# A two-layer hybrid decoder step on eight cores: the sample's key, value and query projections use the prompt's weight tiles, and its caches get four buffers

## The diff under test

The sample's projections now run in unit 5, on the last prompt unit's (`kvq` of unit 7) own weight tiles, each right after the prompt's last use of the tile; before, three tiles of their own were loaded for them. The residual's load and norm move ahead of that, the squares, norms and the rows for the K/V outputs (`sqn`, `sks`, `skt`) go into unit 5's down projection. The residual `sRl` and its transposes move into the room of the state-space coefficients, which are no longer read in layer 1; `qraw` shares a buffer with `sbn`, so that `sbn` is loaded once the queries are normalized, and no longer after `y_stored1`. The caches have four buffers in place of two: four pairs are loaded ahead, and each later pair three pairs ahead. The rest is waits that follow from the moved buffers; a table that names ScalarE's steps is left out below.

```diff
--- before.py
+++ after.py
@@ -205,9 +205,11 @@
         self.identb = sb("identb", [128, 128], BF16)
         self.swapf = sb("swapf", [128, 128], F32)
         self.swapb = sb("swapb", [128, 128], BF16)
+        coefs = self.top
         self.A1r, self.A3r, self.A3B, self.A4r, self.A4B, self.A1B = [sb(n, [128, NG], F32) for n in ("A1r", "A3r", "A3B", "A4r", "A4B", "A1B")]
         self.rho, self.C64, self.nS64, self.Er, self.nEi = [sb(n, [128, NG], F32) for n in ("rho", "C64", "nS64", "Er", "nEi")]
         self.Dv = sb("Dv", [128, D], F32)
+        coefs_end = self.top
         self.gcol = sb("gcol", [128, 4, 8], F32)
         self.epsT = sb("epsT", [128, 1], F32)
         self.mhalf = sb("mhalf", [128, 4], F32)
@@ -376,35 +378,40 @@
         self.OTt = sb("OTt", [128, 8, 512], BF16)
 
         self.top = kv_end - 16384
-        self.sRl = sb("sRl", [64, D], F32)
-        self.sHNl = sb("sHNl", [64, D], BF16)
-        self.sXk, self.sXq = [sb(n, [128, 8, 64], BF16) for n in ("sXk", "sXq")]
         self.skvf = sb("skvf", [64, 512], F32)
+        q_top = self.top
+        self.qraw = sb("qraw", [64, D], F32)
+        self.top = q_top
+        self.sbn = sb("sbn", [64, 4, 256], F32)
         self.sQb = sb("sQb", [64, 2, 4, 2, 64], BF16)
         self.sKb = sb("sKb", [64, 256], BF16)
         self.VPn = sb("VPn", [64, 4, 2, 64], BF16)
         self.KTn = sb("KTn", [128, 2, 64], BF16)
         self.sbc = sb("sbc", [128, 64], F32)
-        self.qss = sb("qss", [64, 20], F32)
         self.onesb = sb("onesb", [128, 128], BF16)
-        self.Vcb = [sb("Vcb", [128, 2, 256], BF16)]
+        self.qsq = sb("qsq", [64, D], F32)
         assert self.top <= kv_end
         self.top = qb_top
-        self.Vcb.append(sb("Vcb", [128, 2, 256], BF16))
-        self.qraw = self.HNt[0:64, 0:2, :].rearrange("p r d -> p (r d)").bitcast(F32)
-        self.qsq = self.HNt[0:64, 2:4, :].rearrange("p r d -> p (r d)").bitcast(F32)
+        self.Vcb = [sb("Vcb", [128, 2, 256], BF16) for i in range(2)]
+        self.top = coefs
+        self.sRl = sb("sRl", [64, D], F32)
+        self.sXk, self.sXq = [sb(n, [128, 8, 64], BF16) for n in ("sXk", "sXq")]
+        self.qss = sb("qss", [64, 20], F32)
+        assert self.top <= coefs_end
         self.scfn = self.HNt[0:64, 2, :].bitcast(F32)
 
         self.top = mark + 16384
-        self.sbn = sb("sbn", [64, 4, 256], F32)
         self.exn = sb("exn", [64, 4, 256], BF16)
         self.QTs2 = sb("QTs2", [128, 2, 256], BF16)
         shh = self.top
-        self.Kcb = [sb("Kcb", [128, 2, 256], BF16) for i in range(2)]
+        self.Kcb = [sb("Kcb", [128, 2, 256], BF16) for i in range(4)]
+        self.Vcb += [sb("Vcb", [128, 2, 256], BF16) for i in range(2)]
         self.VPc = [sb("VPc", [128, 2, 4, 2, 64], BF16) for i in range(2)]
         self.KTc = [sb("KTc", [128, 2, 2, 128], BF16) for i in range(2)]
         self.OTs = sb("OTs", [128, 8, 64], BF16)
         assert self.top <= mark + 2 * 16384
+        self.top = kf_top
+        self.sHNl = sb("sHNl", [64, D], BF16)
         self.top = kf_top
         self.sscf = [sb("sscf", [128, 2, 64], F32) for i in range(2)]
         self.exc = [sb("exc", [128, 2, 64], BF16) for i in range(2)]
@@ -788,21 +795,27 @@
                 first.insert(0, ("yst", u - 1))
             if u in (1, 2, 3, 4):
                 first = self.merge(first, [("skb", 2 * u - 2), ("skb", 2 * u - 1)])
+            if u == 5:
+                first = [("sld",)] + first[:-10] + [("sn", 1)] + first[-10:] + [("stx", 1)]
             if u == 6:
                 first = self.slip(first, self.sample_scores())
             if u == 7:
                 self.spread_tiles(P, up(1, u), first, 4, lambda k: ("sup", 1, k))
             else:
                 spread(up(1, u), first)
-            if u + 2 < 8:
+            if u == 5:
+                for s in kvq(7):
+                    P.append(s)
+                    P.extend({("kvq", 7, 3): [("skv",)], ("kvq", 7, 7): [("sq", 0)], ("kvq", 7, 11): [("sq", 1)]}.get(s, []))
+            elif u + 2 < 8:
                 P.extend(kvq(u + 2))
             second = self.attend(range(4 * u + 7, 4 * u + 8), (4 * u + 4, 4 * u + 8)) if u + 1 < 8 else []
             if u in (1, 5):
                 second.append(("kst", u + 2))
             if u == 5:
-                second = second + [("sld",), ("sn", 1), ("stx", 1)]
+                second = second[:4] + [("sqn",), ("sks",)] + second[4:] + [("skt",)]
             if u == 6:
-                second = self.slip(second, self.sample_cache())
+                second = self.slip(second, self.sample_cache(range(4, 8)))
             if u == 7:
                 self.spread_tiles(P, down(1, u, 0), second, 4, lambda k: ("sdn", 1, 0, k))
             else:
@@ -850,13 +863,12 @@
 
     def sample_scores(self):
 
-        return [("sbl",), ("skv",), ("skc", 0), ("skc", 1), ("sq", 0), ("sq", 1), ("sqn",), ("sks",), ("skk", 0), ("skt",), ("sqt",), ("skk", 1), ("snw", 0), ("snw", 1), ("ssc", 0), ("ssc", 1),
-                ("ssv", 0), ("skc", 2), ("skk", 2), ("ssc", 2), ("ssv", 1), ("skc", 3), ("skk", 3), ("ssc", 3), ("ssv", 2), ("skc", 4)]
-
-    def sample_cache(self):
+        return [("sbl",)] + [("skc", p) for p in range(4)] + [("",)] * 4 + [("sqt",), ("snw", 0), ("snw", 1)] + self.sample_cache(range(4))
+
+    def sample_cache(self, pairs):
         S = []
-        for p in range(4, 9):
-            S += ([("skk", p), ("ssc", p)] if p < 8 else []) + [("ssv", p - 1)] + ([("skc", p + 1)] if p < 7 else [])
+        for p in pairs:
+            S += [("skk", p), ("ssc", p)] + ([("skc", p + 3)] if 1 <= p < 5 else []) + ([("ssv", p - 1)] if p else []) + ([("ssv", p)] if p == 7 else [])
         return S
 
     def tables(self, g):
@@ -948,7 +960,7 @@
         tile = {"up": lambda l, u, ft: [("up", l, u, ft // 4)], "down": lambda l, u, dh, t, r: [("down", l, u, dh, t)],
                 "glu": lambda u, i: [("glu", u, i // 4)], "kvq": lambda u, i: [("kvq", u, i // 4)], "o": lambda u, i: [("o", u, i // 4)]}
         tile.update({"sgl": lambda j: [("glu", 0, j)], "sup": lambda l, k: [("up", l, (2, 7)[l], k)], "sdn": lambda l, dh, t: [("down", l, (2, 7)[l], dh, t)],
-                     "skv": lambda: [("kvq", "s", 0)], "sq": lambda j: [("kvq", "s", 1 + j)], "so": lambda j: [("o", 7, j)]})
+                     "skv": lambda: [("kvq", 7, 0)], "sq": lambda j: [("kvq", 7, 1 + j)], "so": lambda j: [("o", 7, j)]})
         self.wtiles, self.closing_step = [], {}
         number, final = {}, {}
         for i, s in enumerate(P):
...
@@ -1574,6 +1586,7 @@
             if u % 4 == 3 and i == 3:
                 if u > 3:
                     w.wait_ge(*S["kb_stored"].at(u - 4))
+                    w.wait_ge(*S["sn_turned"].at((1,)))
                 e.copy(out=m.Vf[:], in_=v).then_inc(*S["v_copied"].up((u, i)))
         nh = 4 if i < 4 else 8
         if u or i:
@@ -2179,6 +2192,7 @@
             w.wait_ge(*S["n_turned"].at((0, 1, 3)))
         elif k == 1:
             w.wait_ge(*S["s_r_loaded"].at("all"))
+            w.wait_ge(*S["kb_stored"].at(3))
         else:
             w.wait_ge(*S["so_added"].at((1,)))
             w.wait_ge(*S["sn_turned"].at((1,)))
@@ -2263,10 +2277,8 @@
 
     def sp_sld(self, e, w):
         m, S = self.m, self.S
-        w.wait_ge(*S["kvq_made"].at((7, 11)))
         w.wait_ge(*S["s_r_stored"].at("all"))
         e.dma_start(out=m.sRl[:], in_=m.sX).then_inc(*S["s_r_loaded"].dma("all"))
-        e.dma_start(out=m.sbc[:], in_=m.c_sbc.rearrange("p h t -> p (h t)")).then_inc(*S["s_bc_loaded"].dma("all"))
 
     def sp_skb(self, e, w, i):
         m, S = self.m, self.S
@@ -2275,7 +2287,8 @@
 
     def sp_sbl(self, e, w):
         m, S = self.m, self.S
-        w.wait_ge(*S["y_stored1"].at(5))
+        e.dma_start(out=m.sbc[:], in_=m.c_sbc.rearrange("p h t -> p (h t)")).then_inc(*S["s_bc_loaded"].dma("all"))
+        w.wait_ge(*S["sq_normed"].at("all"))
         e.dma_start(out=m.sbn[:], in_=m.c_sbn.rearrange("p k b l t -> p k (b l t)")).then_inc(*S["s_bn_loaded"].dma("all"))
 
     def pool_sbl(self, e, w):
@@ -2295,13 +2308,8 @@
     def dve_skv(self, e, w, b, before, ns):
         m, S = self.m, self.S
         w.wait_ge(*S["skv_made"].at(()))
+        w.wait_ge(*S["kvq_made"].at((7, 3)))
         e.tensor_copy(out=m.skvf[:], in_=m.banks[b][0:64, 0:512]).then_inc(*S["skv_out"].up(()))
-
-    def act_skv(self, e, w, b, before, ns):
-        m, S = self.m, self.S
-        w.wait_ge(*S["skv_out"].at(()))
-        w.wait_ge(*S["n_turned"].at((1, 6, 3)))
-        e.activation(out=m.qsq[:, 0:256], in_=m.skvf[:, 0:256], func=AF.Square).then_inc(*S["skv_sq"].up("k"))
 
     def pe_sq(self, e, w, j, b, before, ns):
         m, S = self.m, self.S
@@ -2313,22 +2321,16 @@
 
     def dve_sq(self, e, w, j, b, before, ns):
         m, S = self.m, self.S
-        if j == 0:
-            w.wait_ge(*S["skv_sq"].at("k"))
-            w.wait_ge(*S["sn_scaled"].at(1))
```

(49 more changed lines are left out.)

## The program it belongs to

```python
# prompt: 16 sequences x 2048 tokens; sample: 128 sequences x 4 new tokens; D_MODEL 1024, 16 query heads and 4 K/V heads of 64, window 128
def _trunk(x, h0_re, h0_im, cache_k, cache_v, ...):
    for layer in range(2):
        hn = rmsnorm(x, norm_mix[layer])
        if layer == 0:
            y, hr, hi = s5_mixer(hn, ...)
        else:
            q = rmsnorm((hn @ w_q[b]).reshape(bsz, length, N_HEADS, HEAD_DIM), q_norm[b])
            if is_prompt:
                o = banded_prompt_attention(q, k_all, v_all, attn_sinks[b])
            else:
                o = window_cache_attention(q, k_all, v_all, attn_sinks[b])
            y = o.reshape(bsz, length, N_HEADS * HEAD_DIM) @ w_o[b]
        x = x + y
        x = x + jnp.square(jax.nn.relu(rmsnorm(x, norm_ffn[layer]) @ w_up[layer])) @ w_down[layer]
        if layer == 0:
            k, v = jnp.split(rmsnorm(x, kv_norm) @ w_kv, 2, axis=-1)
            k_sh = rmsnorm(k.reshape(bsz, length, 4, 64), k_norm)
            v_sh = v.reshape(bsz, length, 4, 64)
            # sample: k_all = cache_k then k_sh, v_all likewise; the last 128 rows are outputs
    return x, ...
```

## The kernel as it stood

| | us |
|---|---|
| median of 3 runs | 3171.67 (3168.18 to 3175.3) |
| the profiled execution's own time | 3164.73 |
| its span, slowest core | 3163.1 |
| spans of the eight cores | 3135.8 to 3163.1 |
| TensorE busy in it | 2815.1 (89%) |
| mean granted TensorE clock of the cores | 0.955 to 0.960 of full |

### One profiled run, no edit

How to read it: one execution, slowest core, us unless ns; L and a number is a source line. 1 busy time by engine, 2 the same in 40 slices (tenths; PEclk the granted TensorE clock), 3 DMA queues, 4 the chain that set the end, 5 groups by cost and what they waited for, 6 DMA issues and landing times.

```text
span 3163.1 us, 48676 instructions; the slowest of 8 cores (3135.8 to 3163.1 us)
## 1 busy us (share of the span) xinstructions
PE 2815.1 (89%) x16771; PEld 1416.3 (45%) x16771; DVE 1225.9 (39%) x2184; ACT 1099.8 (35%) x2041; POOL 1006.1 (32%) x1144
## 2 busy tenths in 40 slices
PE   2576599779999889999989899999999999987999
PEld 2464245334444445444434344444444444433453
DVE  4686146424343343410125444444444444432301
ACT  3433332332313332312144462626252535333120
POOL 2343363625525262614140120304040404024040
PEclk9787799989999999999999999999999999998999
DMA  9999487769768797755453434545453545353344
GB/s 142 161 141 177 134 240 222 197 191 244 201 186 226 215 242 201 226 160 199 167 185 142 160 132 150 181 136 196 143 196 137 193 140 187 129 169 94 100 134 137
DMA packets 170603, 546.68 MB, mean 173 GB/s; under 512 B 25244, under 2 KB 93116, under 8 KB 127804
## 3 DMA queue, kind: packets, MB, share of 16 engines
q1 hardware_dynamic: 114476, 498.21, 49.7%
q0 software_dynamic: 51152, 45.09, 11.7%
q10 hardware_dynamic: 4736, 0.26, 0.2%
HBM read 539.26 MB, written 96.14 MB: 201 GB/s over the span
## 4 chain that ended last, share of the span: by engine, by line
PE 76%; DMA 10%; DVE 4%; issue 3%; ACT 3%; POOL 2%; SPq 2%; DVEq 0%; ACTq 0%; POOLq 0%
PE bank L1322 26%; PE bank L1312 24%; PE bank L1332 6%; PE bank L1343 5%; PE bank L1353 4%; DMA W<-wup 3%; DMA xst<-xp 3%; PE bank L1381 1%; PE bank L1303 1%; DMA trb<-sTr 1%; PE bank L2247 1%; PE bank L1393 1%; PE bank L1251 1%; ACT HN L1479 1%; PE bank L1213 1%
## 5 line engine op out<-in xcount | busy, mean ns | idle before, releaser
L1312 PE MATMUL bank<-XT,W 128*128 128x512 bf16 x4096 | 957.4, 387 | 72.4 <-DMA W<-wup 25.7
L1322 PE MATMUL bank<-W,Hh 128*128 128x512 bf16 x4096 | 942.1, 383 | 3.6 <-DVE Otok L1821 3.3
L1935 POOL TENSOR_TENSOR Hh<-Hh 128x512 bf16<-128x512 bf16 x512 | 551.2, 1080 | 762.9 <-ACT Hh L1550 760.3
L1312 PEld LDWEIGHTS bank<-XT,W 128*128 128x128 bf16 x4096 | 390.8, 99 | 530.8 <-issue 127.3
L1322 PEld LDWEIGHTS bank<-W,Hh 128*128 128x128 bf16 x4096 | 388.9, 98 | 451.6 <-issue 35.5
L1550 ACT ACTIVATE Hh<-bank 128x512 bf16<-128x512 f32 x512 | 306.2, 598 | 701.6 <-PE bank L1312 699.9
L1805 DVE TENSOR_TENSOR scf<-bank,bias 128x512 f32<-128x512 f32 x248 | 160.3, 685 | 302.4 <-PE bank L1381 297.0
L1332 PE MATMUL bank<-W,XTg 128*128 128x512 bf16 x1024 | 231.5, 388 | 22.2 <-DVE HNt L1750 19.3
L1609 ACT ACTIVATE exb<-scf 128x512 bf16<-128x512 f32 x248 | 152.1, 628 | 242.4 <-DVE scf L1805 174.1
L1852 POOL TENSOR_SCALAR rstd<-ssq 128x4 f32<-128x4 f32 x24 | 5.5, 228 | 602.1 <-ACT HNt L1535 601.3
L1332 PEld LDWEIGHTS bank<-W,XTg 128*128 128x128 bf16 x1024 | 101.3, 100 | 149.6 <-issue 35.9
(11 more groups left out here) (366 smaller groups left out, 3023.3 us busy)
## 6 DMA issues: line engine op xcount, KB each, us to landing
W<-wup SPq DMA_DIRECT2D x128, 1024.0 KB, 6.7
W<-wdn SPq DMA_DIRECT2D x128, 1024.0 KB, 5.5
W<-wglu SPq DMA_DIRECT2D x32, 1024.0 KB, 7.3
W<-wkvq SPq DMA_DIRECT2D x27, 1024.0 KB, 5.0
wyb<-sWy SPq DMA_DIRECT2D x48, 384.0 KB, 9.0
wup<-w_up POOLq DMA_DIRECT2D x16, 1024.0 KB, 23.8
wdn<-w_down POOLq DMA_DIRECT2D x16, 1024.0 KB, 27.2
R<-xp SPq DMA_DIRECT2D x8, 2048.0 KB, 18.8
```

The costliest lines, as they stand in the source:

```text
L1312: ins = e.matmul(m.banks[b][:, 0:512], lhsT=W[:, kt, (ft % 4) * 128:(ft % 4 + 1) * 128], rhs=m.XT[:, kt, :], start=(kt == 0), stop=(kt == 7))
L1322: ins = e.matmul(m.banks[b][:, 0:512], lhsT=m.Hh[:, ft, r * 128:(r + 1) * 128], rhs=W[:, f, :], start=(ft == 0), stop=(ft == 31))
L1935: e.tensor_tensor(out=m.Hh[:, ft, :], in0=m.Hh[:, ft, :], in1=m.Hh[:, ft, :], op=ALU.mult).then_inc(*S["squared"].up((l, u, ft)))
```

## Expected

The prediction took TensorE to bound the kernel: 24.6 us of removed waits plus 14 us of recovered clock, minus 5 us for the normalization, made 33.6 us less, 3138 us, with a range of 3118 to 3160.

## Timing with the edit

Change in run time: -1.3%.

The changed kernel takes 0.987 of the time of the kernel before (95% interval 0.984 to 0.990), which is 41 us less on 3171.67 us (31 to 52). The profiled executions took 3128.5 us against 3164.73. Two of the four timed executions of the changed kernel (3267.69 and 3420.74 us) ran with a lower granted clock on whole dies and stand in no comparison here.

A forecast was written before the change was run, and what follows sets the result against it.

The forecast's parts named there:

- Where TensorE bounds the kernel: Layer 1, prompt unit 6: TensorE idled 33 of 193 us between 2797 and 2990 us, at mean clock 0.86.
- The weight waits (11.3 us): Sample's projections in unit 6: TensorE's waits of 6.0 and 5.3 us for weight tiles should vanish.
- the cache waits (13.3 us): Sample's attention in unit 6: with four buffers instead of a one-pair lead, 13.3 us of TensorE waiting should vanish.
- Why the weight waits were there: Query weight reloads stood in SyncE's queue behind the bias load, held by the output store from 2799.33 to 2810.3 us.
- The clock (14 us back): Unit 6: lower clock cost about 22 us of TensorE's busy time; 14 us should return, small cache matmuls remaining.
- The normalization's cost (5 us allowed where it now stands): Unit 5: VectorE and ScalarE alternate while attention also needs them; 5 us allowed as added cost.
- The way to the slower side: GpSimd's late squares and copies delay the down projection, clock stays low, attention stalls: about 3182 us; chance of slower 0.05.

## Review

### Why the prediction was right, and which step of it was wrong

**The outcome.** The forecast was 3138 us (3118 to 3160), a gain of 33.6 us. The measured ratio is 0.987 (0.984 to 0.990), a gain of 41 us, to about 3130 us. The main cause: in the stretch between the output projections of the last two prompt units TensorE no longer waits for memory and gets its clock back. The stretch went from 218.2 to 175.3 us (means of eight cores), and the rest of the kernel added 4.1. Two things do it. Loading the sample's caches three pairs ahead is worth 18.0 us: with the old lead of one pair put back the stretch took 193.3 us. Taking the sample's projections, with their normalization, out of the next unit's up projection, where two of the three stood inside the use of a weight tile, is worth about 24: with them put back there the stretch took 204.7 us, 29.4 more, of which about 5.5 are the projections' own matmuls, which then leave the unit they had moved to. The other 24 are 17.2 us of idle time (9.6 of it waits for weights, about 4 waits for ScalarE beside the normalization, the rest mostly waits for the transposed keys) and about 7 of clock. The two overlap by 4.5 us (18.0 + 29.4 against 42.9).

**Where TensorE bounds the kernel: right.** Before, it idled 33.0 us in the stretch at a mean clock of 0.90; after, 6.0 us at 0.97.

**The weight waits (11.3 us) and the cache waits (13.3 us) vanish: right in size.** After the change no wait for either is left in the stretch, and TensorE's idle time fell by 27.0 us against the 24.6 forecast; a wait of 3.3 us for the prompt attention's results from VectorE went too, which the forecast did not have.

**Why the weight waits were there: wrong in the main.** The prediction took them to come from SyncE's queue, held for 11 us by the store of the unit's output with the reloads of the query weights behind it, and from the reloads. The reloads do not make them: with three tiles reloaded for the projections in the new kernel, in the unit where they now stand, that stretch stayed at 57.5 us. The held queue makes little of them. With the wait for the store put back into the new kernel the queue stood for 10.4 us and the stretch stayed at 175.2. In the old kernel it held back the load of the first query tile for only about 3 us: the up tile whose buffer that load needs was in use until about 2808.6 us, and the load went out at about 2811.5. And with the projections put back at their old places in the new kernel, with nothing holding the queue, the weight waits were 9.6 us in place of 11.4 (means of eight cores; the two kernels also differ in their cache buffers). A run that moved the sample's bias load, and with it the wait for the store, behind the reloads in the old kernel took 221.9 us for the stretch in place of 218.2; but it also moved both query projections one group of matmuls earlier, so that both lie inside the use of the second up tile where one did before. So it does not show that the queue costs nothing.

What costs is where the projections stand: inside the use of a prompt tile. With three weight buffers, one is then held by the half-used prompt tile and the two others by tiles that last 1.9 us each, and the next prompt tile can be loaded only when the held one is done. In the old kernel with the bias load moved, the tile's last matmuls started at 2822.16 us, the load went out at about 2824, and TensorE went on at 2832.78. With the projections at the boundaries between tiles, still in their old unit of the old kernel, still reloaded, still behind the store, the weight waits fell from 11.4 to 2.5 us (means of eight cores). One thing was not isolated: loads go out in the order in which the old tiles are done, so with nested tiles the load of a later tile goes out first (the second query tile's before the first's, the fourth up tile's before the third's).

The forecast's number came out right since a wait of TensorE that is removed is worth its length whatever made it, and that was luck in part: the change freed the queue and moved the projections out of the tiles in one step. An engineer who had only freed the queue would have gained about 2 us of weight waits by these figures, not 11.

**The clock (14 us back): right in kind, somewhat too high.** Busy time fell by 16.1 us in the stretch, of which the moved projections are about 5.5 (each takes 1.85 us in the timeline), so the clock gave back about 10.6. That part of it goes with the waits is shown by the kernel with the caches loaded one pair ahead: with the same instructions, 13.1 us more idle time came with 5.0 us more busy time, and the clock went from 1.00 in the slice before the first wait of 6 us to 0.76 in the slice that holds the second. The levels are 1.2 and 2.4 GHz, and 0.76 is a mixture of them over 20 us. The Trainium skill, "TensorE: Matmul & The Clock Gate", Part 1, says that a hardware monitor halves the array's clock after idleness and releases it after sustained work; the traces agree for the falls to 0.85 and 0.76 at the two cache waits of 6 us. After the change no wait over 1.4 us is left and the mean is still 0.97 and not 1.00: on one core the clock is 1.00 until 54 us before the end of the stretch and 0.88, 0.95 and 0.74 in the three slices of 20 us that follow, with TensorE busy for about 19 us of each. What lowers it there, in the part with the small cache matmuls, was not isolated.

**The normalization's cost (5 us allowed where it now stands): too high.** In the unit it moved to, beside the down projection, projections and normalization together cost 5.9 us (57.5 us with them there and 51.6 without), and the projections alone are 5.5. Beside the up projection the normalization did cost something: waits for ScalarE's results before the up matmuls were 4.7 us against 0.5. The residual's norm, moved forward, added 3.3 us ahead of the projections (2.4 of it one wait for VectorE's transposed copies) and took a wait of 3.3 us for VectorE's normalized rows away behind them.

**The sum.** Forecast: 33.6 us. Measured by stretches: idle time 27.0, clock about 10.6, the rest of the busy time moved and not gained; 42.9 less in the stretch and 4.1 more elsewhere, 38.8 in all. The cost allowed for was nearly absent, which outweighs the clock term that was too high.

**The way to the slower side** did not come about. The fear was that GpSimd, held by the store with the cache loads behind it, would deliver its squares late. It waits 5.3 us for the store with all eight loads behind it, but its squares are needed only by the down projection, and TensorE waits for none of them.

### What to carry to other kernels

When extra work with its own weight tiles is threaded into a stream with few buffers, put it at the boundary between two tiles, not inside one: a half-used tile holds a buffer for as long as the insertion lasts, and the next big tile starts to load only when the held one is done. Before a wait is put down to a blocked queue, look when the first load behind the block could have gone out at all, and how much loaded work lies ahead of it: in the old kernel 11 us of blocking held a load back for about 3, and in the new one 10.4 us of blocking hid behind tiles already loaded, each good for 7 us. An experiment that moves one step of a spread list moves the others too: compare the places of all of them before its time is read. And where a tuned kernel waits briefly for memory, count the clock too: here 13.1 us of waiting cost 18.0.

### What the runs showed that was not expected

Three more megabytes of weights in the unit to which the projections moved, in tiles that are each used for 1.9 us and stand between two prompt tiles, cost nothing: the stretch took 57.5 us with and without them.

Cores of one execution can part in a stretch in which they run the same program. In the kernel with the caches one pair ahead, six cores took 191.4 to 192.8 us for the stretch and two took 197.4 and 197.9. These two waited 15.5 and 13.5 us for their caches, the others 12.0 to 12.9, and their clock was 0.91 and 0.90 against 0.93 to 0.94. Between the slowest and a core of 191.7 us, 3.4 of the 6.2 us are idle time and 2.8 busy time.
